# A four-layer hybrid trunk: each inner normalisation in another order, and the product behind it token-major with its first four weight chunks split early

## The chip, the cores and the metric

One core of one Trainium2 chip runs the kernel. The metric is the device time of one execution in microseconds (us); several executions are given by their median.

## The reference, cut to what matters

Two layers, batch 1, 256 tokens, width 2048. Layer 0 mixes tokens by MoBA attention (at 256 tokens one block, so plain causal attention with 16 heads of 128), layer 1 by retention (8 heads, keys of 256, values of 512). Each is followed by a gated feed-forward network of 5632 hidden features with a causal convolution of width 3. After every one of these four stages there is a residual sum and a layer normalisation.

```
for i in range(DEPTH):
    m = moba_mixer(h, ...) if i % 2 == 0 else retention_mixer(h, ...)
    h = layer_norm(ALPHA * h + m, ln_g[i, 0], ln_b[i, 0])
    f = conv_ffn(h, ...)     # (gelu(conv(h @ w_gate)) * conv(h @ w_value)) @ w_out
    h = layer_norm(ALPHA * h + f, ln_g[i, 1], ln_b[i, 1])
# retention: per head  q,k = rope(h @ wq), rope(h @ wk);  v = h @ wv;  g = silu(h @ wg)
#            y = groupnorm((q k^T * decay) v) * g;   m = concat(y) @ wo
```

## The kernel before

**Arithmetic.** Each float32 operand of a large product is split into a rounded part and the rest (hi and lo, both of a type that TensorE takes in one pass), and a product is hi*hi + hi*lo + lo*hi. All weights come as one stream of 912 chunks of 256 rows x 512 columns (512 KB). SyncE loads a chunk into `raw`, a ring of four slots (L268); ScalarE rounds it into `w_hi` (`round_chunk`, its copy is L518); VectorE subtracts into `w_lo` (`split_chunk`, L740); TensorE multiplies. `stream` on ScalarE and VectorE waits for the product of chunk s (the semaphore `products`) and then converts chunk s+4 into the slot that it leaves, with other work hung in by slots. SyncE loads the next raw chunk into a slot when VectorE has split the one in it (`lo_ready`). Slots are counted in turns of four.

**Three forms of product.** Token-major (`multiply_tile`, L282 to L285): a 128 x 128 tile of activations stands in the array and 512 weight columns stream, six matmuls for a chunk and a half t of the tokens (t=0: tokens 0-127, t=1: tokens 128-255), twelve for a chunk. Feature-major (L299 to L303): weights stand and 256 tokens stream, 24 matmuls. Wide (`wide_multiply`, L341 and L344): weights stand and x_hi and x_lo stream together, 512 columns, then the w_lo part with 256: 16 matmuls, used by the up-projections of the feed-forward network.

**Accumulators.** PSUM has four pairs of banks: `acc_a` and `acc_b` (together acc_ab), `acc_c` and `mid` (acc_cm).

**The boundary.** Three inner normalisations stand between stages (stage 1 behind the attention's output product, stage 2 behind the first network, stage 3 behind the retention's output product); a fourth ends the program. At the end of the product ahead of one, the last two chunks (HOLD) do t=0 for both first, signal `first_tile`, and then t=1. VectorE meanwhile does `last_residual` for t=0: the residual sum (L846), the statistics (L852, L855); GpSimd makes 1/sqrt(variance + eps) (L715, L718); then the same for t=1. The normalised rows are made in pieces of 128 x 256 elements, one `center` (L861) and one `scale_shift` (L869) each, in NORM_ORDER, which alternates t=0 and t=1. When both halves of a piece are done, `turn_piece` transposes it on TensorE (L367, four 128 x 128 transposes), ScalarE rounds it into x_hi (L518) and VectorE makes x_lo (L757, `low_x`). `first_product` needs both halves of piece p for its chunk p, so it starts after piece 0 of both halves; the other six pieces are turned between its chunks.

**After the boundary.** Stage 1 and 3: `first_product` is the first gate block of the up-projection, wide, into acc_ab. The value block follows in acc_cm, then they alternate. Stage 2: it is the query/key block of head 0, feature-major, into acc_a; per head then the value block (acc_b, token-major), the gate block (acc_c, token-major) and the next head's query/key block (acc_a, feature-major), with the small steps of the head (scores, values, group norm, transposes L489) hung into them.

## Time and profile before

| what | value |
|---|---|
| median of 3 runs | 2641.39 us (2640.68 to 2641.85) |
| the profiled execution's own time | 2640.04 us |
| its span | 2638.2 us |
| TensorE (PE) busy | 2603.5 us (99%) |
| VectorE (DVE) busy | 1600.7 us (61%) |
| ScalarE (ACT) busy | 1258.8 us (48%) |
| GpSimd (POOL) busy | 15.2 us (1%) |
| mean granted TensorE clock | 0.995 |
| DMA, mean over the span | 187 GB/s |

Times in the trace are us from the start of the span. PEld is TensorE's weight load, which runs beside its matmuls. A granted clock of 1.00 is 2.4 GHz, 0.50 is 1.2 GHz. The profiled execution's own time is 1.8 us over its span and 1.35 us under the median.

### The profile page before, as it was taken

Reading aid. Unit: us, or ns where it says so; the run is one execution under the profiler, and the core shown is the slowest. Engines: PE = TensorE matmul, PEld = TensorE weight load, DVE = VectorE, ACT = ScalarE, POOL = GpSimd, SP = SyncE. Lnnn points to the kernel's source line nnn. Section 1 sums busy time; section 2 is a strip of 40 time slices with the busy share of each in tenths; the row PEclk is TensorE's granted clock in tenths of the full one; section 3 lists DMA queues with packets and bytes.
Section 4 is the critical chain, followed back from the end, with each engine's and each line's share of the span. In section 5 each row is a group of like instructions: output and inputs, shape, how many; then the busy total and the mean of one; then the engine's idle time right before and its main releaser. Section 6 shows DMA issues by size and latency. Waiting matters only on the chain.

```text
span 2638.2 us, 40802 instructions
## 1 busy us (share of the span) xinstructions
PE 2603.5 (99%) x14368; PEld 2265.8 (86%) x14368; DVE 1600.7 (61%) x1842; ACT 1258.8 (48%) x1387; POOL 15.2 (1%) x38
## 2 busy tenths in 40 slices
PE   8999999999999999999999999999999999999998
PEld 8999888888888888888888888888788888888886
DVE  5666657666666654475555555555666666665455
ACT  4444435565656543334444444443365656554332
POOL 0000000000000000000000000000000000000000
PEclk9999999999999999999999999999999999999999
DMA  6555564555555666555555555566455555556554
GB/s 222 175 167 167 176 227 154 191 191 189 187 189 190 202 216 196 191 177 180 171 185 175 176 174 182 178 222 195 156 183 191 191 191 189 193 190 228 195 188 147
DMA packets 136978, 493.78 MB, mean 187 GB/s; under 512 B 15056, under 2 KB 17104, under 8 KB 135888
## 3 DMA queue, kind: packets, MB, share of 16 engines
q1 hardware_dynamic: 133136, 481.49, 55.2%
q10 hardware_dynamic: 3776, 11.37, 1.2%
q8 instruction: 46, 0.75, 0.1%
q14 instruction: 20, 0.16, 0.0%
HBM read 490.70 MB, written 2.10 MB: 187 GB/s over the span
## 4 chain that ended last, share of the span: by engine, by line
PE 98%; DVE 1%; DMA 0%; POOL 0%; issue 0%; ACT 0%; DVEq 0%; POOLq 0%; ACTq 0%
PE acc_ab L341 12%; PE acc_cm L341 12%; PE acc_ab L282 11%; PE acc_ab L284 11%; PE acc_ab L285 11%; PE acc_ab L344 6%; PE acc_cm L344 6%; PE acc_ab L299 5%; PE acc_ab L303 5%; PE acc_ab L301 5%; PE acc_cm L282 3%; PE acc_cm L285 3%; PE acc_cm L284 3%; PE acc_cm L367 1%; PE acc_cm L471 0%; DVE h L861 0%
## 5 line engine op out<-in xcount | busy, mean ns | idle before, releaser
L740 DVE TENSOR_TENSOR w_lo<-raw,w_hi 128x1024 fp32r<-128x1024 f32 x912 | 1106.1, 1223 | 832.2 <-ACT w_hi L518 823.7
L518 ACT ACTIVATE w_hi<-raw 128x1024 fp32r<-128x1024 f32 x912 | 950.1, 1057 | 874.3 <-PE acc_ab L285 468.9
L341 PE MATMUL acc_ab<-x_parts,w_hi 128*128 128x512 f32 x1408 | 493.5, 394 | 0.0
L341 PE MATMUL acc_cm<-x_parts,w_hi 128*128 128x512 f32 x1408 | 489.1, 392 | 0.0
L344 PE MATMUL acc_ab<-x_parts,w_lo 128*128 128x256 f32 x1408 | 395.3, 281 | 0.0
L344 PE MATMUL acc_cm<-x_parts,w_lo 128*128 128x256 f32 x1408 | 394.2, 280 | 0.0
L341 PEld LDWEIGHTS acc_ab<-x_parts,w_hi 128*128 128x128 f32 x1408 | 265.7, 189 | 57.9
L341 PEld LDWEIGHTS acc_cm<-x_parts,w_hi 128*128 128x128 f32 x1408 | 264.3, 188 | 57.8
L299 PE MATMUL acc_ab<-x_parts,w_hi 128*128 128x256 f32 x1024 | 293.1, 286 | 2.1 <-DVE w_lo L740 2.1
L303 PE MATMUL acc_ab<-x_parts,w_lo 128*128 128x256 f32 x1024 | 288.1, 281 | 0.0
L301 PE MATMUL acc_ab<-x_parts,w_hi 128*128 128x256 f32 x1024 | 286.4, 280 | 0.0
L282 PE MATMUL acc_ab<-w_hi,hid_hi 128*128 128x512 f32 x704 | 273.9, 389 | 0.0
L284 PE MATMUL acc_ab<-w_lo,hid_hi 128*128 128x512 f32 x704 | 273.9, 389 | 0.0
L285 PE MATMUL acc_ab<-w_hi,hid_lo 128*128 128x512 f32 x704 | 273.9, 389 | 0.0
L344 PEld LDWEIGHTS acc_ab<-x_parts,w_lo 128*128 128x128 f32 x1408 | 266.7, 189 | 0.0
L344 PEld LDWEIGHTS acc_cm<-x_parts,w_lo 128*128 128x128 f32 x1408 | 265.4, 188 | 0.0
L299 PEld LDWEIGHTS acc_ab<-x_parts,w_hi 128*128 128x128 f32 x1024 | 194.5, 190 | 2.9 <-issue 2.5
L301 PEld LDWEIGHTS acc_ab<-x_parts,w_hi 128*128 128x128 f32 x1024 | 194.7, 190 | 0.5
L303 PEld LDWEIGHTS acc_ab<-x_parts,w_lo 128*128 128x128 f32 x1024 | 193.9, 189 | 0.0
L282 PEld LDWEIGHTS acc_ab<-w_hi,hid_hi 128*128 128x128 f32 x704 | 132.2, 188 | 27.7
L285 PEld LDWEIGHTS acc_ab<-w_hi,hid_lo 128*128 128x128 f32 x704 | 132.2, 188 | 27.5
L284 PEld LDWEIGHTS acc_ab<-w_lo,hid_hi 128*128 128x128 f32 x704 | 132.2, 188 | 27.0
(111 smaller groups left out, 2840.5 us busy)
## 6 DMA issues: line engine op xcount, KB each, us to landing
raw<-in_weights_dram SPq DMA_DIRECT2D x912, 512.0 KB, 3.5
ln_gain<-in_ln_g_dram ACTq DMA_DIRECT2D x4, 1024.0 KB, 7.4
ln_bias<-in_ln_b_dram ACTq DMA_DIRECT2D x4, 1024.0 KB, 11.0
h<-in_x_dram SPq DMA_DIRECT2D x4, 512.0 KB, 8.4
decay_sb<-in_decay_tab_dram ACTq DMA_DIRECT2D x1, 1024.0 KB, 7.4
out_dram<-h SPq DMA_DIRECT2D x4, 256.0 KB, 2.5
out_dram<-h ACTq DMA_DIRECT2D x3, 256.0 KB, 2.5
conv_par<-in_conv_in_dram ACTq DMA_DIRECT2D x1, 352.0 KB, 12.2
```

What stands on the lines that cost most here:

```text
L282: pe.matmul(o, xh[:, kt + k, c], wh[:, k], start=first and k == 0, stop=False, skip_group_check=True)
L284: pe.matmul(o, xh[:, kt + k, c], wl[:, k], start=False, stop=False, skip_group_check=True)
L285: done = pe.matmul(o, xl[:, kt + k, c], wh[:, k], start=False, stop=True, skip_group_check=True)
L299: pe.matmul(o, wh[:, k, c], xh[:, kt + k, :], start=first and k == 0 and f % 2 == 0, stop=False, skip_group_check=True)
L301: pe.matmul(o, wh[:, k, c], xl[:, kt + k, :], start=False, stop=False, skip_group_check=True)
L303: last = pe.matmul(o, wl[:, k, c], xh[:, kt + k, :], start=False, stop=True, skip_group_check=True)
L341: pe.matmul(acc[:, f], wh[:, k, c], x_parts[:, CK * s + k].rearrange("p a n -> p (a n)"), start=s == 0 and k == 0, stop=False, skip_group_ ...
L344: last = pe.matmul(acc[:, f, SEQ:2 * SEQ], wl[:, k, c], x_hi[:, CK * s + k, :], start=False, stop=True, skip_group_check=True)
L367: last = pe.transpose(x_bank(p)[:, f, t * P:(t + 1) * P], h[:, t, p * PIECE + f * P:p * PIECE + (f + 1) * P], ident[:])
L518: return act.activation(o, i, ACT.Copy)
L740: dve.tensor_tensor(wl, raw[:, s], wh.bitcast(F32), ALU.subtract).then_inc(lo_ready, 1)
```

## The change

The normalisation works in eight units of 128 tokens x 512 columns (UNITS, as (t, column block)): both column blocks 0 and 1 of tokens 0-127, then those of tokens 128-255, then the rest alternating. The product ahead holds four chunks, not two, and turns units 0 and 1 between its own last matmuls. The product behind is token-major, into acc_a: tokens 0-127 through its first four chunks, then tokens 128-255 through the same four, then chunk by chunk. Those four chunks would need all ring slots while the held chunks stand there; so they come earlier in the weight stream, ahead of chunk 0, 14 or 12 of the product ahead (stage 1, 2, 3), and are split into the arena, in parts that are free by then. In stages 1 and 3 the token-major result has to be turned back to feature-major: ScalarE copies it to `gate_tok`, TensorE transposes it into acc_b (eight transposes), ScalarE copies that to conv_u. In stage 2 the product behind is now the value block of head 0, and a head's order becomes query/key, gate, next head's value block. Loops around the changed places are partly unrolled.

```diff
...
-NORM_ORDER = [(0, 0)] + [one for p in range(PIECES - 1) for one in ((0, p + 1), (1, p))] + [(1, PIECES - 1)]
-NORMS = len(NORM_ORDER)
+UNITS = [(0, 0), (0, 1), (1, 0), (1, 1), (0, 2), (1, 2), (0, 3), (1, 3)]
+NORMS = len(UNITS)
+CENTERED = [0, 1, 4, 2, 3, 5, 6, 7]
...
+Q_FFN0 = Q_WO + NBLK * XQ + 1
...
+EARLY_WO, EARLY_OUT, EARLY_RWO = 0, 14, 12
+EARLY_TURN = [None, Q_WO + (NBLK - 1) * XQ, Q_OUT0 + OQ + (HCH + EARLY_OUT) // RING,
+              Q_RWO + (NBLK - 1) * RQ + EARLY_RWO // RING]
...
+def position(turn, i, early):
+    i += RING if early is not None and i >= early else 0
+    return turn + i // RING, i % RING
...
+                             1 + RING if s + 1 == early_at else 1)
...
+                        multiply_tile(acc, 1, parts(slot, TOKENS), xh, xl, CK * s, False).then_inc(products, 1)
+                        for step in held.get(chunks - s, ()):
+                            step()
...
+            def turn_unit(stage, u):
+                t, n = UNITS[u]
+                pe.wait_ge(ln_done, NORMS * (stage - 1) + u + 1)
+                if u >= 4:
+                    pe.wait_ge(x_ready, PIECES * stage + u - 3)
+                for f in range(4):
+                    last = pe.transpose(unit_bank(u)[:, f], h[:, t, n * COLS + f * P:n * COLS + (f + 1) * P],
+                                        ident[:])
+                last.then_inc(x_turned, 1)
+            def held_units(stage):
+                return {2: [lambda: turn_unit(stage, 0)], 1: [lambda: turn_unit(stage, 1)]}
+            def early_product(stage, turn, used):
+                turns = {(0, 2): 2, (0, 3): 3, (1, 1): 4, (1, 2): 5}
+                eh, el = early[stage]
+                pe.wait_ge(a_free, used)
+                pe.wait_ge(lo_ready, RING * EARLY_TURN[stage] + RING)
+                for t in range(TT):
+                    for s in range(RING):
+                        pe.wait_ge(x_ready, PIECES * stage + TT * t + s // 2 + 1)
+                        multiply_tile(acc_a, t, (eh[:, s], el[:, s]), x_hi, x_lo, CK * s, s == 0)
+                        if (t, s) in turns:
+                            turn_unit(stage, turns[t, s])
+                for s in range(RING):
+                    kt = CK * (RING + s)
+                    pe.wait_ge(lo_ready, RING * turn + s + 1)
+                    for t in range(TT):
+                        pe.wait_ge(x_ready, PIECES * stage + 4 + s // 2 * TT + t + 1)
+                        last = multiply_tile(acc_a, t, parts(s, TOKENS), x_hi, x_lo, kt, False)
+                        if s == 1 and t == 0:
+                            turn_unit(stage, 7)
+                    last.then_inc(products, 1)
+                    if s == 0:
+                        turn_unit(stage, 6)
...
+            product(Q_WO + XQ, XCH, acc_b, b_free, N_WO, o_hi, o_lo, False)
+            product(Q_WO + 2 * XQ, XCH, acc_a, a_free, N_WO + 1, o_hi, o_lo, False, early_at=XCH)
+            product(EARLY_TURN[1] + 1, XCH, acc_b, b_free, N_WO + 1, o_hi, o_lo, False, held=held_units(1))
...
+                early_product(stage, q_in, n_in)
+                def turn_gate():
+                    pe.wait_ge(conv_copied, 2 * FSTEPS * layer + 1)
+                    for f in range(4):
+                        for t in range(TT):
+                            done = pe.transpose(by_feature(acc_b)[:, f, t * P:(t + 1) * P],
+                                                gate_tok[:, t, f * P:(f + 1) * P], ident[:])
+                    done.then_inc(gate_turned, 1)
+                wide_product(q_in + 1, acc_cm, c_free, nc_in, {1: [turn_gate]})
+                wide_product(q_in + 1 + XQ, acc_ab, a_free, n_in + 1)
...
-                product(turn, XCH, acc_b, b_free, NB_RET + hd, x_hi, x_lo, False, {
+                product(turn, XCH, acc_b, b_free, NB_RET + hd, x_hi, x_lo, True)
+                product(turn + XQ, XCH, acc_c, c_free, NC_RET + hd, x_hi, x_lo, False, {
                     3: [lambda: retention_scores(hd)]})
-                product(turn + XQ, XCH, acc_c, c_free, NC_RET + hd, x_hi, x_lo, False, {
-                    0: [lambda: retention_values(hd)]})
-                return {1: [lambda: retention_turn(hd)]}
+                return {0: [lambda: retention_values(hd)], 5: [lambda: retention_turn(hd)]}
...
+            def round_early(stage, s):
+                act.wait_ge(raw_in[s], 16 * EARLY_TURN[stage] + 16)
+                copy(early[stage][0][:, s], raw[:, s]).then_inc(hi_ready, 1)
+            def early_slots(stage, early_at):
+                return ({early_at - RING: [lambda: round_early(stage, 2), lambda: round_early(stage, 3)]},
+                        {early_at - RING - 1: [lambda: round_early(stage, 0), lambda: round_early(stage, 1)]})
...
+            def early_stream(stage, turn, last):
+                units = {1: [0], 2: [1], 3: [2, 3, 4, 5]}
+                for s in range(RING):
+                    act.wait_ge(products, RING * (turn - 1) + s + 1)
+                    round_chunk(turn, s, TOKENS)
+                    for u in units.get(s, ()):
+                        round_unit(stage, u)
+                stream(turn, RING, {0: [lambda: round_unit(stage, 6)], RING - 1: last},
+                       {0: [lambda: round_unit(stage, 7)]}, then=FEATURES)
...
+                def gate_copy():
+                    act.activation(gate_tok[:], acc_a, ACT.Copy).then_inc(conv_copied, 1)
+                def gate_feature():
+                    act.wait_ge(gate_turned, layer + 1)
+                    copy(conv_u[:], by_feature(acc_b)).then_inc(a_free, 1)
...
+                first = {3: [gate_feature, lambda: gate_start(0)], 5: [lambda: gelu(0)],
+                         XCH - 1: [lambda: conv_first_part(acc_cm)]}
+                stream(q_in + 1, XCH, first, place=FEATURES, then=FEATURES)
...
+            def layer_norm(stage, turn):
+                def middle(u):
+                    center(stage, u, *UNIT_COLS[u])
+                def scaled(u):
+                    scale_shift(stage, CENTERED.index(u), *UNIT_COLS[u])
+                def low(u):
+                    low_unit(stage, u)
                 dve.wait_ge(ln_params_in, 32 * stage)
                 last_residual(stage, 0, first_tile, FIRST_DONE[stage])
...
+                middle(0)
+                middle(1)
+                scaled(0)
+                scaled(1)
+                middle(4)
+                low(0)
+                last_residual(stage, 1, products, RING * turn, wait=False)
+                low(1)
                 dve.wait_ge(ln_mean, TT * stage)
...
+                middle(2)
+                middle(3)
+                scaled(2)
+                scaled(3)
+                low(2)
+                split_chunk(turn, 0, TOKENS)
+                low(3)
+                middle(5)
+                scaled(4)
+                middle(6)
+                scaled(5)
+                low(4)
+                split_chunk(turn, 1, TOKENS)
+                low(5)
+                middle(7)
+                scaled(6)
+                scaled(7)
+                split_chunk(turn, 2, TOKENS)
+                low(6)
+                low(7)
+                split_chunk(turn, 3, TOKENS)
...
+            early_in, early_behind = early_slots(1, XCH)
+            stream(Q_WO + 2 * XQ, XCH, merged(early_in, {
+                XCH - 1: [lambda: residual(1, 2, acc_a, a_free, N_WO + 1)]}), early_behind, early_at=XCH)
+            stream(EARLY_TURN[1] + 1, XCH - RING)
+            layer_norm(1, Q_FFN0)
...
-                stream(turn, XCH, {3: [lambda: decay_scores(hd)]})
-                stream(turn + XQ, XCH, {0: [lambda: group_stats(hd)], 2: [lambda: group_norm(hd)],
-                                        XCH - 1: [lambda: gate_y(hd)]},
-                       behind={0: [lambda: group_mean(hd)]}, then=then)
...
+                stream(turn, XCH, {XCH - 1: [lambda: rotate_qk(hd)]}, place=FEATURES, then=TOKENS)
+                stream(turn + XQ, XCH, {3: [lambda: decay_scores(hd)]})
+                return ({0: [lambda: group_stats(hd)], 2: [lambda: group_norm(hd)], 3: [lambda: gate_y(hd)],
+                         6: [lambda: low_y(hd)]}, {0: [lambda: group_mean(hd)]})
...
+    def with_early(blocks, at, first):
+        return list(blocks[:-1]) + [blocks[-1][:at], first[:RING], blocks[-1][at:], first[RING:]]```

VectorE, from the last splits of the attention's output product into normalisation 1, as it stood before. L740 is a split of a weight chunk, L846 and L852 the residual sum and statistics of one half, L861 a centering, L869 a scaling, L757 the low part of x.

```order
L740 TENSOR_TENSOR w_lo<-raw,w_hi 128x1024 x7
L846 SCALAR_TENSOR_TENSOR h<-h,acc_ab 128x512
L852 BN_STATS ln_stats<-h 128x6
L855 BN_AGGR ln_mv<-ln_stats 128x2
L861 SCALAR_TENSOR_TENSOR h<-h,ln_mv,ln_gain 128x256 x2
L846 SCALAR_TENSOR_TENSOR h<-h,acc_ab 128x512
L852 BN_STATS ln_stats<-h 128x6
L855 BN_AGGR ln_mv<-ln_stats 128x2
L869 SCALAR_TENSOR_TENSOR h<-h,ln_rstd,ln_bias 128x256
```

The two halves' sums stand close together, ahead of all scaling. The same place now (L854 is the split, L978 the sum, L993 the centering, L1001 the scaling, L889 the low part of x):

```order
L854 TENSOR_TENSOR w_lo<-raw,w_hi 128x1024 x5
L978 SCALAR_TENSOR_TENSOR h<-h,acc_ab 128x512
L984 BN_STATS ln_stats<-h 128x6
L987 BN_AGGR ln_mv<-ln_stats 128x2
L993 SCALAR_TENSOR_TENSOR h<-h,ln_mv,ln_gain 128x512 x2
L1001 SCALAR_TENSOR_TENSOR h<-h,ln_rstd,ln_bias 128x512 x2
L993 SCALAR_TENSOR_TENSOR h<-h,ln_mv,ln_gain 128x512
L889 TENSOR_TENSOR x_parts<-acc_cm,x_parts 128x4x128
L978 SCALAR_TENSOR_TENSOR h<-h,acc_ab 128x512
```

The first unit is centred, scaled and turned, and its low part made, ahead of the second half's sum. TensorE at the same place now, from the last six matmuls ahead of the first turned unit (L308 to L311 are the token-major matmuls, L414 the transposes, `early_hi` the early chunks in the arena):

```order
L308 MATMUL acc_ab<-w_hi,o_hi 128x512
L310 MATMUL acc_ab<-w_lo,o_hi 128x512
L311 MATMUL acc_ab<-w_hi,o_lo 128x512
L414 MATMUL acc_cm<-ident,h 128x128 x4
L308 MATMUL acc_ab<-w_hi,o_hi 128x512
L310 MATMUL acc_ab<-w_lo,o_hi 128x512
L311 MATMUL acc_ab<-w_hi,o_lo 128x512
L308 MATMUL acc_ab<-w_hi,o_hi 128x512
L310 MATMUL acc_ab<-w_lo,o_hi 128x512
L311 MATMUL acc_ab<-w_hi,o_lo 128x512
L414 MATMUL acc_cm<-ident,h 128x128 x4
L308 MATMUL acc_ab<-early_hi_81,x_parts 128x512
```

Before, eight transposes in a row stood between the last matmul of one product and the first of the next; now four stand ahead of the last tile and four behind it.

## Rows read from the trace of the kernel before

**Rows 1.** The page: the chain of work that ended last, its shares by engine.
```profile
PE 98%; DVE 1%; DMA 0%; POOL 0%; issue 0%; ACT 0%; DVEq 0%; POOLq 0%; ACTq 0%
```

**Rows 2.** Waits of PE, whole span: who waited for whom, us in total, times, longest.
```profile
PE acc_cm L367 <- DVE h L869: 13.7, 6, 3.5
```

**Rows 3.** Timeline, PE, boundary 1: start, duration, engine, line, operation, [idle before it].
```profile
398.09 0.39 PE L285 MATMUL acc_ab<-w_hi,o_lo 128*128 128x512 f32 x1
402.01 1.11 PE L367 MATMUL acc_cm<-ident,h 128*128 128x128 f32 x4 [3.54 <-DVE h L869]
403.99 1.11 PE L367 MATMUL acc_cm<-ident,h 128*128 128x128 f32 x4 [0.86 <-DVE h L869]
404.76 0.78 PE L341 MATMUL acc_ab<-x_parts,w_hi 128*128 128x512 f32 x1
...
431.13 0.39 PE L341 MATMUL acc_ab<-x_parts,w_hi 128*128 128x512 f32 x1
...
431.48 0.39 PE L341 MATMUL acc_cm<-x_parts,w_hi 128*128 128x512 f32 x1
```

**Rows 4.** Timeline, PE, ends of the products around boundaries 2 and 3.
```profile
1136.54 0.39 PE L285 MATMUL acc_ab<-w_hi,hid_lo 128*128 128x512 f32 x1
...
1169.94 0.28 PE L303 MATMUL acc_ab<-x_parts,w_lo 128*128 128x256 f32 x1
1170.06 0.40 PE L282 MATMUL acc_ab<-w_hi,x_parts 128*128 128x512 f32 x1
...
1888.05 0.39 PE L285 MATMUL acc_ab<-w_hi,y_lo 128*128 128x512 f32 x1
...
1920.63 0.39 PE L341 MATMUL acc_cm<-x_parts,w_hi 128*128 128x512 f32 x1
```

**Rows 5.** Windows, boundary 1: busy (instructions) by engine, granted clock, DMA share, GB/s.
```profile
core 0: us, PE busy (x) PEld busy (x) DVE busy (x) ACT busy (x) POOL busy (x), PEclk, DMA share, GB/s
402.00:408.60 6.60, 5.72 (x20) 4.74 (x21) 6.60 (x15) 1.19 (x2) 0.00 (x0) 0.50 0.01 1
408.60:431.50 22.90, 22.90 (x143) 20.46 (x142) 19.24 (x30) 10.35 (x13) 0.00 (x0) 1.00 0.48 156
```

**Rows 6.** The chain in order of time: transposes between matmuls (start, us, what).
```profile
422.44 0.44 PE acc_cm L367 x4
...
1223.39 0.87 PE acc_cm L489 x8
```

**Rows 7.** Timeline, DVE: two successive splits in a token-major product.
```profile
391.52 1.23 DVE L740 TENSOR_TENSOR w_lo<-raw,w_hi 128x1024 fp32r<-128x1024 f32 x1 [1.49 <-ACT w_hi L518]
...
394.24 1.23 DVE L740 TENSOR_TENSOR w_lo<-raw,w_hi 128x1024 fp32r<-128x1024 f32 x1 [1.49 <-ACT w_hi L518]
```

**Rows 8.** Timeline, DVE, POOL and ACT, normalisation 1.
```profile
395.87 0.69 DVE L846 SCALAR_TENSOR_TENSOR h<-h,acc_ab 128x512 f32<-128x512 f32 x1 [0.40 <-PE acc_ab L285]
...
397.32 0.26 DVE L855 BATCH_NORM_AGGREGATE ln_mv<-ln_stats 128x2 f32<-128x24 f32 x1
...
398.23 0.68 POOL L718 TENSOR_TENSOR ln_rstd<-ln_ve,neg_half 128x1 f32<-128x1 f32 x1
...
403.16 0.60 ACT L518 ACTIVATE x_parts<-acc_cm 128x512 fp32r<-128x512 f32 x1 [3.59 <-PE acc_cm L367]
...
403.86 0.68 DVE L757 TENSOR_TENSOR x_parts<-acc_cm,x_parts 128x512 fp32r<-128x512 f32 x1
```

**Rows 9.** Timeline, DVE, last normalisation: centering and scaling of 512 columns.
```profile
2629.23 0.74 DVE L861 SCALAR_TENSOR_TENSOR h<-h,ln_mv,ln_gain 128x512 f32<-128x512 f32 x1
2629.89 0.74 DVE L869 SCALAR_TENSOR_TENSOR h<-h,ln_rstd,ln_bias 128x512 f32<-128x512 f32 x1
```

**Rows 10.** The tile raw, whole span: instructions (ns min/median/max) and DMA landing.
```profile
L518 ACT ACTIVATE w_hi<-raw x912: 1039/1062/1068, 7.4 to 2615.2; 128x1024 fp32r<-128x1024 f32 x183
L740 DVE TENSOR_TENSOR w_lo<-raw,w_hi x912: 1206/1226/1230, 8.4 to 2616.4; 128x1024 fp32r<-128x1024 f32 x183
...
DMA to landing us min/median/max: 3.0/3.5/9.5
```

**Rows 11.** DMA issues, 340 to 400 us and 1080 to 1136 us: count, KB, median us to landing.
```profile
raw<-in_weights_dram SPq DMA_DIRECT2D x21, 512.0 KB, 4.3
```

More of the change, by code:

```diff
@@ L179, in build_trunk, with early_views @@
             ("rsin", [P, SEQ], F32))
+        def early_views(stage, hi_at, lo_at):
+            return [nc.alloc_sbuf_tensor_at(f"early_{n}{stage}", [P, RING, CK, COLS], F32R, offset=arena_at + at)
+                    for n, at in (("hi", hi_at), ("lo", lo_at))]
+        part = word * KT * SEQ
+        early = [None, early_views(1, 2 * part, 3 * part), early_views(2, 0, word * FT * SEQ),
+                 early_views(3, 0, 2 * part)]
         acc_ab, acc_cm = [ctx.enter_context(nc.psum_tensor(n, [P, 4, COLS], F32)) for n in ("acc_ab", "acc_cm")]
@@ L593, in load_tables @@
                 act.dma_start(mask[:], causal).then_inc(tables_in, 16)
-            stream(Q_ATTN, XCH, behind=merged(x_slots(0), {1: [load_tables]}), place=FEATURES, then=FEATURES)
+            stream(Q_ATTN, XCH, behind=merged(x_slots(), {1: [load_tables]}), place=FEATURES, then=FEATURES)
             with act.Fori(0, GROUPS - 1) as g:
@@ L660, in load_behind_hidden @@
                     load_ln_params(2 * layer + 2)
-                for i in range(NBLK // 2):
-                    slots = merged(behind_value(FSTEPS - 1), {4: [load_behind_hidden]}) if i == 0 else {}
-                    stream(q_out + OQ * i, 2 * HCH - (RING if last and i == NBLK // 2 - 1 else 0), slots,
-                           then=FEATURES if i == NBLK // 2 - 1 and not last else TOKENS)
+                stream(q_out, 2 * HCH, merged(behind_value(FSTEPS - 1), {4: [load_behind_hidden]}))
+                if last:
+                    stream(q_out + OQ, 2 * HCH - RING)
+                else:
+                    stream(q_out + OQ, HCH)
+                    stream(q_out + OQ, HCH - RING, *early_slots(2, EARLY_OUT), at=HCH, early_at=EARLY_OUT)
             ffn(0, Q_FFN0, N_FFN0, NC_FFN0, Q_OUT0, False)
-            for p in range(AHEAD):
-                round_x(2, p)
             def load_ret_tables():
@@ L995, in ffn @@
                 stream(q_out - XQ, XCH, value_block(FSTEPS - 1), place=FEATURES, then=TOKENS)
                 stage = 2 * layer + 2
[L999 to L1007 removed]
+                stream(q_out, HCH, merged(behind_value(FSTEPS - 1), {
+                    HCH - 1: [lambda: residual(stage, 0, acc_a, a_free, n_out)]}))
```

357 lines of the change are left out of this document (171 added, 186 removed).

## The prediction

> **What bounds the kernel now.** I read the chain of waits first: 98% of it is TensorE [rows 1], so a microsecond counts only where TensorE gets it back. Its waits over the whole span come almost all from one place, the transposes at the normalisations, which wait for VectorE's scaling: 13.7 us in six waits [rows 2]. The timeline shows where. The last matmul of the attention's output product starts at 398.09 and its successor could follow 0.23 us later, at 398.32; the first product of the next stage gives its place to the following one at 431.48 [rows 3]. So boundary 1 takes 33.16 us. Boundary 2 runs from 1136.77 to 1170.06, 33.29 us, and boundary 3 from 1888.28 to 1920.63, 32.35 us [rows 4]. In each, TensorE stands for some 3.5 us, then for nearly 1 more [rows 3]. From 402.0 to 408.6 it also works at a granted clock of 0.50, the 1.2 GHz level, after that idle time; from 408.6 on it is back at 1.00 [rows 5]. The busy 5.72 us of the slow stretch would be about half at 2.4 GHz, so the clock costs some 2.9 us beside the idle time.
>
> **Prices.** A token-major chunk (12 matmuls) takes 2.72 us, the distance of two successive splits that follow it [rows 7]; half t of a chunk 1.36. A pair of wide matmuls takes 0.345 to 0.35 us [rows 3], a wide chunk (8 pairs) 2.78. A feature-major matmul takes 0.12 us [rows 4], a chunk of 24 of them 2.88. Four transposes between matmuls cost 0.44 us and eight 0.87 [rows 6]. On VectorE a residual sum to the end of its statistics takes 1.71 us, and GpSimd ends 1/sqrt 1.33 us later [rows 8]; one centering or scaling of 512 columns 0.66 us [rows 9]; the high part of a unit on ScalarE 0.60, the low part on VectorE 0.68 [rows 8]; a weight chunk 1.06 on ScalarE and 1.23 on VectorE [rows 10].
>
> **Walk through the new boundary.** Count from T, the end of the last half t=0. TensorE then has four halves t=1, up to T+5.44. VectorE: sum and statistics from T+0.27 to 1.98, centering of units 0 and 1 to 3.4 (1/sqrt is there at 3.3), scaling to 4.1 and 4.75. Unit 0 is ready at about 4.2, when TensorE has done three halves (4.08): it waits 0.1, turns it (to 4.65), does the last half (6.0) and turns unit 1 (6.45). ScalarE and VectorE have both parts of unit 0 ready at 6.2, so the early product begins at 6.45 without idle time. VectorE takes the second half's sum at 6.3, ends its statistics at 8.0, makes low unit 1 until 8.7, centres and scales units 2 and 3 until 10.65 and 11.3. TensorE needs low unit 1 at 9.2 and scaled unit 2 at 10.5: again about 0.1 us late. Unit 3 is turned by 13.0, low unit 2 is there at 12.7. Units 4 and 5 are scaled at 15.75 and 17.1, TensorE asks at 15.7 and 17.7. Units 6 and 7 come at 20.8 and 21.5, over a microsecond ahead; the split of ring slot 3 ends at 27.1 and is wanted at 28.5. The product ends at T+31.2, which is 25.8 us after T+5.44: eight chunks at 2.72 are 21.8, eight turned units at 0.44 are 3.5, waits are 0.5.
>
> **The sum.** Each boundary shrinks to 25.8: by 7.4, by 7.5 and by 6.5 us, together 21.4. In stages 1 and 3 the wide block is replaced by a token-major one; that is already in the 25.8. Turning the gate back costs eight transposes in each, 2 x 0.87 = 1.7 us; its two copies on ScalarE are hidden, since the transposes stand 5.5 us behind the product's end and a copy of 1024 columns takes about 1.06. In stage 2 the form of the first block changes from feature-major to token-major, but over the stage the number of each form is the same (8 query/key, 16 others), so the 8 x 0.16 = 1.3 us which the boundary gains is paid back in head 0. Left: 21.4 - 1.7 - 1.3 = 18.4 us. Retention's small steps move to later slots, with more room than they had; TensorE waits for none of them now, and the moved ones each keep at least two chunks (5.4 us) to their reader, so I cost them at nothing. VectorE loses two sums of the gate's halves. The number of weight chunks, loads and splits is unchanged (912).
>
> **The four early chunks** must pass through the raw ring while TensorE lives on the four ring chunks, 10.9 us of work. Let X be the moment when the product of chunk e-5 ends (e is the first chunk behind the early ones). VectorE splits e-1 until X+2.4 and the early ones until 3.6, 4.8, 6.0; the load of e starts at 3.6. With a landing of 4.3 us, the median of the loads around boundaries 1 and 2 [rows 11], e is split at X+10.2 and wanted at 10.9. The last early chunk is loaded from 2.4, split at 9.1, and only then its raw slot takes e+3, split at 15.7. In stages 1 and 2 that is wanted at 19.0 or later. In stage 3 e is the first held chunk, and the halves t=0 eat the ring at twice the speed: e+3 is wanted at X+15.0, so TensorE waits about 0.75 us. The bounds: with the shortest landing, 3.0 us, nothing waits; the longest, 9.5 us [rows 10], at every one of these loads would cost 7.2, 7.2 and 11.2 us. I take the median of these windows, since the longest is one load beside megabytes of parameters.
>
> For the handoffs at units 0, 2 and 4, which I found within 0.1 us of TensorE's demand, I add 0.5 us a boundary (one late row of VectorE): between nothing and 2 us. So 18.4 - 0.75 - 1.5 = 16.1 us. The profiled execution (2640.04) would take 2623.9; it is 1.35 under the median of the runs, so the median goes to 2625.3, say 2625.
>
> **Against the change** speaks one question: do transposes keep TensorE's clock up? Now they run in groups of four between matmuls at the full clock: 0.44 us at 422.44 [rows 6], granted clock 1.00 [rows 5]. The Trainium skill, page TensorE: Matmul & The Clock Gate, Part 4 (PE-mode transpose), says that transpose-mode work does not count as busy for the clock the way matmuls do; by it, the new boundary with its transposes beside short waits could fall to 1.2 GHz, and the total would be rival 2's; the trace so far has the turned pieces at the full clock.
>
> **The rivals.**
> 1. *VectorE stays late.* The chain of sum, centering, scaling and low parts has no slack at units 2 and 4. If its steps take 0.1 us more each over the some twenty from T+6.3, TensorE waits 2 us more a boundary, 6 in all: 2631. For it: three handoffs within 0.1 us, each through three engines. Against: every step has a row of the same size. It also covers that the change does only part of what it says and a stall of 2 us remains.
> 2. *The clock falls all the same.* At 1.2 GHz over a stretch as now, 2.9 us a boundary are lost: 2634. For it: the slow stretch now begins with the transposes. Against: only idle times of some 3.5 us precede the slow stretch now, and the new ones are a tenth of that.
> 3. *The ring runs dry: slower.* Early chunks and the serial pair of loads behind them starve TensorE. With landing L the waits sum to about 2 x (2L - 11.8) + (2L - 7.8) = 6L - 31.4; they reach 18.4 at L = 8.3 us, and at the longest landing of 9.5 the time is 2641.4 - 18.4 + 25.6 = 2649. For it: landings of 9.5 exist. Against: the median there is 4.3.
> 4. *Within 0.2%.* Rivals 1 and 3 in part, 13 us lost: about 2638.
>
> **The numbers.** My forecast 66%, rival 1 20%, rival 2 5%, rival 4 5%, rival 3 2%; 2% for a saving beyond the sum. About 0.2% (5.3 us) is what a measurement of this kernel can tell from no change, so faster means under 2636.1. Forecast, rivals 1 and 2 and the larger saving lie there, 0.93; within, 0.05; slower, 0.02. The range takes the sum with no wait at all and some 2 us more (2621) up to between rivals 1 and 2 (2633): the forecast, most of rival 1, leaving out rivals 3, 4 and half of 2.
>
> **What would show it.** Right: no idle of TensorE over 0.5 us at the three boundaries; 25.8 us, give or take 1, from the last t=1 matmul's end (transposes of units 0 and 1 counted in) to the next block's first; granted clock 1.00 there; a group of eight transposes in the second chunk of the value block; TensorE's waits in total under 10 us. Wrong: waits of the token-major matmuls for `w_lo` ahead of or in the held chunks (rival 3), transposes of units 2 or 4 waiting over 1 us for VectorE (rival 1), 0.4 us matmuls at a clock of 0.50 (rival 2), or new waits inside the retention's heads.

## The result, and the profile of the changed kernel

Over 15 runs each the kernel before took 2641.5 us (2640.0 to 2643.23) and the changed one 2635.2 us (2627.19 to 2643.62): ratio 0.9968, 95% interval 0.9961 to 0.9976. It is faster, by 6.3 us where 16.1 were forecast, and outside the forecast range. The changed kernel's times do not scatter evenly. They form three groups 8 us apart: six at 2627.2 to 2629.6, eight at 2635.0 to 2637.3, one at 2643.6. The profiled execution (2629.62 us, span 2627.8) is of the lowest group, so its trace can show only part of what is missing from the median.

The page, busy time by engine and the shares of the chain that ended last:

```profile
PE 2601.2 (99%) x14320; PEld 2255.9 (86%) x14320; DVE 1592.8 (61%) x1792; ACT 1196.5 (46%) x1338; POOL 15.6 (1%) x38
...
PE 94%; DVE 2%; DMA 1%; ACT 1%; issue 1%; POOL 0%; DVEq 0%; SPq 0%; ACTq 0%; POOLq 0%
```

TensorE's waits over the whole span (line, releaser: us in total, times, longest):

```profile
PE acc_cm L395 <- DMA h<-in_x_dram: 6.0, 1, 6.0
PE acc_ab L308 <- DVE w_lo L854: 3.4, 6, 1.8
PE acc_ab L325 <- DVE w_lo L854: 2.1, 1, 2.1
PE acc_ab L374 <- DVE w_lo L854: 1.4, 2, 0.7
PE acc_ab L308 <- DVE o_lo L940: 1.1, 1, 1.1
PE acc_cm L414 <- DVE h L1001: 0.5, 1, 0.5
```

The 13.7 us at the normalisations [rows 2] are down to 0.5. What stands out now is waits for `w_lo`, the low part of a weight chunk: 3.4 us at L308 and 1.4 at L374. The timeline of TensorE at boundary 1, with the marks of boundaries 2 and 3 (to be read against [rows 3, 4]):

```profile
397.84 0.39 PE L311 MATMUL acc_ab<-w_hi,o_lo 128*128 128x512 f32 x1
398.74 0.66 PE L414 MATMUL acc_cm<-ident,h 128*128 128x128 f32 x4 [0.52 <-DVE h L1001]
...
400.62 0.60 PE L414 MATMUL acc_cm<-ident,h 128*128 128x128 f32 x4
400.98 0.48 PE L308 MATMUL acc_ab<-early_hi,x_parts 128*128 128x512 f32 x1
...
425.87 0.39 PE L374 MATMUL acc_cm<-x_parts,w_hi 128*128 128x512 f32 x1
...
431.42 1.03 PE L514 MATMUL acc_ab<-ident,gate_tok 128*128 128x128 f32 x8
...
1133.48 0.39 PE L311 MATMUL acc_ab<-w_hi,hid_lo 128*128 128x512 f32 x1
...
1160.94 0.29 PE L325 MATMUL acc_ab<-x_parts,w_hi 128*128 128x256 f32 x1
...
1880.21 0.39 PE L311 MATMUL acc_ab<-w_hi,y_lo 128*128 128x512 f32 x1
...
1907.67 0.39 PE L374 MATMUL acc_cm<-x_parts,w_hi 128*128 128x512 f32 x1
```

The walk can be checked on it. Each row of L311 is the last matmul of the third half t=1. At boundary 1 its successor could follow at 398.07, which is T+4.08, so T is 393.99 and T+5.44 is 399.43. The value block begins at 425.87, 26.44 us later. The same reckoning gives 25.87 us at boundary 2 (from 1135.07) and 25.87 at boundary 3 (from 1881.80). The forecast was 26.3 for each, 25.8 and 0.5 for handoffs. Only unit 0 of boundary 1 is late. The chain that ends in it:

```profile
394.25 0.69 DVE L978 SCALAR_TENSOR_TENSOR h<-h,acc_ab 128x512 f32<-128x512 f32 x1 [3.12 <-PE acc_ab L311]
396.88 0.95 POOL L832 TENSOR_TENSOR ln_rstd<-ln_ve,neg_half 128x1 f32<-128x1 f32 x1
397.93 1.42 DVE L1001 SCALAR_TENSOR_TENSOR h<-h,ln_rstd,ln_bias 128x512 f32<-128x512 f32 x2 [0.52 <-POOL ln_rstd L832]
```

GpSimd is done at 397.8, 3.8 us behind T, where the walk had 3.3: VectorE and behind it TensorE stand for 0.52 us. Units 1 to 7 and the whole early product run without idle time. The granted clock and the work in a stretch of the boundary and in two of the gate and value products (the columns as in [rows 5]):

```profile
core 0: us, PE busy (x) PEld busy (x) DVE busy (x) ACT busy (x) POOL busy (x), PEclk, DMA share, GB/s
397.00:410.00 13.00, 12.48 (x64) 9.98 (x62) 11.57 (x18) 5.26 (x7) 1.58 (x3) 1.00 0.05 10
480.00:880.00 400.00, 400.00 (x2309) 352.59 (x2308) 270.97 (x328) 216.64 (x252) 0.00 (x0) 1.00 0.56 189
1960.00:2360.00 400.00, 400.00 (x2309) 351.55 (x2308) 270.70 (x325) 217.77 (x254) 0.00 (x0) 1.00 0.57 189
```

The clock of 0.50 [rows 5] is gone; it is 1.00 at boundaries 2 and 3 as well (windows 1130 to 1145 and 1876 to 1890). So the boundaries gave what they should, and the loss must be elsewhere. In this execution it begins with three places. Two are in the second gate block, the third block of the up-projection, once in each network (here the first of them), where TensorE stands for a weight chunk; one is at a down-projection:

```profile
462.69 0.28 PE L377 MATMUL acc_ab<-x_parts,w_lo 128*128 128x256 f32 x1
463.67 0.50 PE L374 MATMUL acc_ab<-x_parts,w_hi 128*128 128x512 f32 x1 [0.70 <-DVE w_lo L854]
...
925.51 0.47 PE L308 MATMUL acc_ab<-w_hi,hid_hi 128*128 128x512 f32 x1 [1.76 <-DVE w_lo L854]
```

What VectorE and ScalarE did ahead of 463.67:

```profile
438.05 1.03 ACT L589 ACTIVATE conv_u<-acc_ab 128x1024 f32<-128x1024 f32 x1 [1.72 <-PE acc_cm L377]
439.11 2.08 ACT L715 ACTIVATE conv_g<-conv_u,conv_par 128x256 f32<-128x256 f32 x4
...
446.70 1.28 ACT L738 ACT_TABLE_LOAD   x1 [3.62 <-DVE conv_g L1095]
...
456.83 1.23 DVE L854 TENSOR_TENSOR w_lo<-raw,w_hi 128x1024 fp32r<-128x1024 f32 x1 [2.10 <-ACT w_hi L589]
457.97 3.24 DVE L1095 SCALAR_TENSOR_TENSOR conv_v<-conv_u,conv_par,conv_v 128x255 f32<-128x255 f32 x8
461.25 1.23 DVE L1108 TENSOR_TENSOR conv_v<-conv_v,conv_g 128x1024 f32<-128x1024 f32 x1
462.39 1.22 DVE L854 TENSOR_TENSOR w_lo<-raw,w_hi 128x1024 fp32r<-128x1024 f32 x1
```

The gate's copy, first tap, other taps and GELU (the convolution is made of three taps, one product for each shift of the tokens) stand at chunks 3 to 5 of the first value block, since the gate has to be turned first; in the loop they stood at chunks 0 to 2. ScalarE waits 3.62 us at GELU for VectorE's taps, so the weight conversions behind it are late. The value block's own steps (taps 3.24 us, product 1.23) follow before either engine has caught up, and the split that TensorE wants at 462.8 starts at 462.39 and ends at 463.6.

### The profile page after: what moved, and what is told of

Same layout as the page of the kernel before. It is cut to its first block, busy times and chain, and to the rows that moved or that the text cites. A ratio compares the mean times of both kernels' runs of the same rounds, so it can differ in the third digit from the quotient of the medians.

```text
span 2627.8 us, 40288 instructions
## 1 busy us (share of the span) xinstructions
PE 2601.2 (99%) x14320; PEld 2255.9 (86%) x14320; DVE 1592.8 (61%) x1792; ACT 1196.5 (46%) x1338; POOL 15.6 (1%) x38
## 4 chain that ended last, share of the span: by engine, by line
PE 94%; DVE 2%; DMA 1%; ACT 1%; issue 1%; POOL 0%; DVEq 0%; SPq 0%; ACTq 0%; POOLq 0%
PE acc_cm L374 12%; PE acc_ab L308 11%; PE acc_ab L311 11%; PE acc_ab L310 11%; PE acc_ab L374 10%; PE acc_cm L377 6%; PE acc_ab L377 5%; PE acc_ab L325 5%; PE acc_ab L329 5%; PE acc_ab L327 5%; PE acc_cm L311 3%; PE acc_cm L308 3%; PE acc_cm L310 3%; DMA raw<-in_weights_dram 1%; ACT w_hi L589 1%
## 5 line engine op out<-in xcount | busy, mean ns | idle before, releaser
L854 DVE TENSOR_TENSOR w_lo<-raw,w_hi 128x1024 fp32r<-128x1024 f32 x900 | 1092.1, 1223 | 836.4 <-ACT w_hi L589 832.3
L589 ACT ACTIVATE w_hi<-raw 128x1024 fp32r<-128x1024 f32 x900 | 938.9, 1056 | 922.1 <-PE acc_ab L311 449.0
L374 PE MATMUL acc_cm<-x_parts,w_hi 128*128 128x512 f32 x1408 | 489.4, 391 | 0.0
L374 PE MATMUL acc_ab<-x_parts,w_hi 128*128 128x512 f32 x1280 | 444.9, 392 | 1.4 <-DVE w_lo L854 1.4
L377 PE MATMUL acc_cm<-x_parts,w_lo 128*128 128x256 f32 x1408 | 393.6, 280 | 0.0
L377 PE MATMUL acc_ab<-x_parts,w_lo 128*128 128x256 f32 x1280 | 357.8, 280 | 0.0
L374 PEld LDWEIGHTS acc_cm<-x_parts,w_hi 128*128 128x128 f32 x1408 | 264.3, 188 | 58.3
L325 PE MATMUL acc_ab<-x_parts,w_hi 128*128 128x256 f32 x1024 | 291.4, 285 | 2.1 <-DVE w_lo L854 2.1
L329 PE MATMUL acc_ab<-x_parts,w_lo 128*128 128x256 f32 x1024 | 287.5, 281 | 0.0
L374 PEld LDWEIGHTS acc_ab<-x_parts,w_hi 128*128 128x128 f32 x1280 | 240.2, 188 | 55.1 <-DVE w_lo L854 2.0
L308 PE MATMUL acc_ab<-w_hi,hid_hi 128*128 128x512 f32 x704 | 274.1, 389 | 2.2 <-DVE w_lo L854 2.2
L310 PE MATMUL acc_ab<-w_lo,hid_hi 128*128 128x512 f32 x704 | 273.9, 389 | 0.0
L311 PE MATMUL acc_ab<-w_hi,hid_lo 128*128 128x512 f32 x704 | 273.9, 389 | 0.0
L377 PEld LDWEIGHTS acc_cm<-x_parts,w_lo 128*128 128x128 f32 x1408 | 265.1, 188 | 0.1
L377 PEld LDWEIGHTS acc_ab<-x_parts,w_lo 128*128 128x128 f32 x1280 | 241.0, 188 | 0.0
L325 PEld LDWEIGHTS acc_ab<-x_parts,w_hi 128*128 128x128 f32 x1024 | 193.6, 189 | 3.0 <-issue 2.5
L327 PEld LDWEIGHTS acc_ab<-x_parts,w_hi 128*128 128x128 f32 x1024 | 194.0, 189 | 0.5
L329 PEld LDWEIGHTS acc_ab<-x_parts,w_lo 128*128 128x128 f32 x1024 | 193.3, 189 | 0.0
L308 PEld LDWEIGHTS acc_ab<-w_hi,hid_hi 128*128 128x128 f32 x704 | 132.1, 188 | 30.3 <-issue 3.0
L310 PEld LDWEIGHTS acc_ab<-w_lo,hid_hi 128*128 128x128 f32 x704 | 132.2, 188 | 27.4
L311 PEld LDWEIGHTS acc_ab<-w_hi,hid_lo 128*128 128x128 f32 x704 | 132.2, 188 | 27.4
## 6 DMA issues: line engine op xcount, KB each, us to landing
raw<-in_weights_dram SPq DMA_DIRECT2D x912, 512.0 KB, 4.0
h<-in_x_dram SPq DMA_DIRECT2D x4, 512.0 KB, 8.5
```

The source lines that it names most:

```text
L308: pe.matmul(o, xh[:, kt + k, c], wh[:, k], start=first and k == 0, stop=False, skip_group_check=True)
L310: pe.matmul(o, xh[:, kt + k, c], wl[:, k], start=False, stop=False, skip_group_check=True)
L311: done = pe.matmul(o, xl[:, kt + k, c], wh[:, k], start=False, stop=True, skip_group_check=True)
L325: pe.matmul(o, wh[:, k, c], xh[:, kt + k, :], start=first and k == 0 and f % 2 == 0, stop=False, skip_group_check=True)
L327: pe.matmul(o, wh[:, k, c], xl[:, kt + k, :], start=False, stop=False, skip_group_check=True)
L329: last = pe.matmul(o, wl[:, k, c], xh[:, kt + k, :], start=False, stop=True, skip_group_check=True)
```

## The experiments

The first question was where the 8 us between the groups go. Three theories were put to the first four kernels: the parameter loads of the normalisation (2 MB beside the weight stream), the early chunks' way through the raw ring, and the instruction fetch of a longer program.

**1. The same kernel again**, no edit, to profile another execution.

> The changed kernel, unaltered: its 15 times fall into three groups, 6 at 2627 to 2630, 8 at 2635 to 2637, one at 2644, some 8 us apart, where the kernel before stays within 3.3 us. Both theories expect the groups again. Parameter theory (the 2 x 1 MB loads of the normalisation's parameters hold up weight chunks): a profile of a slow execution shows TensorE waiting some 8 to 10 us for w_lo in a down-projection, near 925 or 2405 us. Early-chunk theory: it shows that wait at 370, 1110 or 1870 us, where the early chunks are split. Fetch theory (longer unrolled code): an idle TensorE or ScalarE with no releaser.

Measured: 2628.7 us (runs 2635.78, 2627.44, 2627.73, 2636.47, 2628.7), ratio 0.9956 (0.9942 to 0.997). The profile is of the 2635.78 execution, of the upper group. TensorE's waits for `w_lo` in it, but for the 2.1 us at L325, which stand there as before:

```profile
PE acc_ab L308 <- DVE w_lo L854: 1.6, 3, 1.0
PE acc_ab L374 <- DVE w_lo L854: 1.4, 2, 0.7
...
```

In sum they are shorter than in the lower group's trace, and no other wait is over 6.2 us, the load of x at the start. No wait of 8 us exists, and none of the three theories holds in the form stated. The 8 us are inside busy time, which only a count per window shows (same columns as above; the window of 480 to 880 stands first):

```profile
480.00:880.00 400.00, 400.00 (x2310) 352.58 (x2309) 271.01 (x327) 216.71 (x252) 0.00 (x0) 1.00 0.57 189
1960.00:2360.00 400.00, 400.00 (x2267) 349.81 (x2265) 266.77 (x322) 210.88 (x245) 0.00 (x0) 1.00 0.56 185
```

Both windows are 100% busy at a granted clock of 1.00, and the second does 43 matmuls fewer. A count takes in what the window's edges cut, so the time of a pair (512 and 256 columns) is better read from the starts: successive matmuls of L374 start 346.7 ns apart in the one and 353.3 in the other, 1.9% more. Over the 1280 pairs of a loop that is 8.4 us. The instructions of L374 between 2000 and 2300 us agree, first in the changed kernel's first trace:

```profile
L374 PE MATMUL acc_cm<-x_parts,w_hi x444: 391/391/391, 1999.7 to 2286.3; 128*128 128x512 f32 x148
```

and in this one (ns, min/median/max):

```profile
L374 PE MATMUL acc_cm<-x_parts,w_hi x442: 397/397/397, 2000.0 to 2291.5; 128*128 128x512 f32 x148
```

There is next to no scatter: in both windows of the first trace and in the first window here the matmuls of L374 take 391 to 393 ns, in the slow windows (the second here, and those of experiments 4 and 8) always 397. The pace changes at the wait in the second network:

```profile
1943.06 0.28 PE L377 MATMUL acc_ab<-x_parts,w_lo 128*128 128x256 f32 x1
1944.03 0.50 PE L374 MATMUL acc_ab<-x_parts,w_hi 128*128 128x512 f32 x1 [0.70 <-DVE w_lo L854]
...
1944.48 0.40 PE L374 MATMUL acc_ab<-x_parts,w_hi 128*128 128x512 f32 x1
```

Ahead of the wait a matmul of 512 columns takes 0.39 us, behind it 0.40, to the end of the loop of wide products.

**2. Parameters of 512 columns only.**

```diff
-                act.dma_start(ln_gain[:], ln_g[stage - 1].partition_broadcast(P)).then_inc(ln_params_in, 16)
-                act.dma_start(ln_bias[:], ln_b[stage - 1].partition_broadcast(P)).then_inc(ln_params_in, 16)
+                c = slice(0, COLS)
+                act.dma_start(ln_gain[:, c], ln_g[stage - 1][c].partition_broadcast(P)).then_inc(ln_params_in, 16)
+                act.dma_start(ln_bias[:, c], ln_b[stage - 1][c].partition_broadcast(P)).then_inc(ln_params_in, 16)
...
-                                         in1=ln_gain[:, c], op0=ALU.subtract, op1=ALU.mult).then_inc(ln_part, 1)
+                                         in1=ln_gain[:, 0:c.stop - c.start], op0=ALU.subtract, op1=ALU.mult).then_inc(ln_part, 1)
...
```

The kernel leaves out the other 1536 columns of gain and bias and uses the first 512 in their place, so its output is not the reference's; only its time is of use. The same holds for experiment 3.

> The changed kernel with only the first 512 columns of gain and bias loaded (256 KB each in place of 1 MB) and used for all columns. Parameter theory: the groups vanish, all times at 2626 to 2628, no wait for w_lo at the down-projections (1.76 and 0.44 us in the profile of the change). Early-chunk and fetch theories: the groups stay, median near 2635.

Measured: 2628.6 us (2626.94, 2628.6, 2635.06, 2635.14, 2625.86), ratio 0.996 (0.9946 to 0.9974). Its trace has no wait at the down-projections, and the groups stay, so the parameter loads are not the cause of the 8 us. That they cause the 1.76 us is not shown by this experiment alone, since experiment 1's trace has none of these waits either, with the loads whole.

**3. The same edit in the kernel before.**

> The kernel before with the same cut of the parameter loads. Parameter theory: no difference (within 1 us of 2641), since its ring survived the loads: ScalarE waited 6.0 and 6.9 us for a weight chunk there and TensorE nothing. Other theories say nothing else; a gain over 1 us would mean that the loads cost the kernel before too.

Measured: 2640.88 us over ten runs (2640.0 to 2643.45), ratio 0.9998 (0.9988 to 1.0007). No difference, and no second group 8 us up.

**4. The whole parameters, in quarters two chunks apart.**

```diff
+            def load_ln_part(stage, q):
+                c = slice(q * D // 4, (q + 1) * D // 4)
...
+                return {first + 2 * q: [lambda q=q: load_ln_part(stage, q)] for q in range(4)}
...
-                dve.wait_ge(ln_params_in, 32 * stage)
+                dve.wait_ge(ln_params_in, 128 * stage)
```

> The changed kernel with each parameter row loaded in quarters of 256 KB, gain and bias, two chunks apart. Parameter theory: at most 0.5 MB stands ahead of a weight chunk (about 1.3 us at the 400 GB/s seen there), so the groups vanish and the time is 2626 to 2628. Early-chunk and fetch theories: the groups stay, median near 2635.

Measured: 2627.97 us (2634.93, 2627.5, 2626.58, 2627.97, 2636.09), ratio 0.9954 (0.994 to 0.9968). No wait at the down-projections, and the groups stay. Its profile is of the 2634.93 execution, and here the first loop is the slow one (the window of 1960 to 2360 has 2310 matmuls):

```profile
480.00:880.00 400.00, 400.00 (x2266) 349.81 (x2265) 265.89 (x320) 211.66 (x246) 0.00 (x0) 1.00 0.56 186
```

With all first theories down, a new one: each of the two waits of 0.70 us stands just ahead of a loop, and the pace of the loop is drawn anew as TensorE resumes. It says that a kernel without these waits has no groups, and that such a wait in the kernel before brings a run of 8 us more. Four more kernels test it and the size of the boundary's terms.

**5. The gate's steps one chunk earlier.** The chunk numbers are those at which ScalarE's and VectorE's streams take the steps in.

```diff
-                first = {3: [gate_feature, lambda: gate_start(0)], 5: [lambda: gelu(0)],
+                first = {2: [gate_feature, lambda: gate_start(0)], 4: [lambda: gelu(0)],
...
-                stream(q_in + 1, XCH, {4: [lambda: gate_taps(0)], XCH - 1: [
+                stream(q_in + 1, XCH, {3: [lambda: gate_taps(0)], XCH - 1: [
```

> The changed kernel with the first gate's steps one chunk earlier in the value block (copy and first tap at chunk 2, taps at 3, GELU at 4, in place of 3, 4, 5). The profiles of the change show why: the up-projection's loop runs either at 346.7 ns a pair of wide matmuls or at 353.3, and keeps it to its end; both profiles with a slow loop, and all with a fast one, have a wait of 0.70 us of TensorE for w_lo in the gate block just ahead of the loop. Stall theory (the pace is drawn anew when TensorE resumes after a wait): with the wait gone, no slow loops, all times near 2626. Loop theory (the pace is drawn at the loop's entry, whatever was ahead): the groups stay, a slow loop in about a quarter of cases, median near 2628 to 2635.

Measured: 2624.78 us (2624.31, 2624.78, 2626.75, 2625.21, 2624.64), ratio 0.9938 (0.9924 to 0.9951). TensorE's waits:

```profile
PE acc_cm L395 <- DMA h<-in_x_dram: 6.0, 1, 6.0
PE acc_ab L325 <- DVE w_lo L854: 2.1, 1, 2.1
...
PE acc_ab L308 <- DVE w_lo L854: 0.8, 3, 0.3
PE acc_cm L414 <- DVE h L1001: 0.5, 1, 0.5
```

The row of L374 is gone, the windows hold 2309 and 2310 matmuls, and five runs lie within 2.5 us. The median is 10.4 us under that of the 15 runs of the changed kernel and 3.9 under that of experiment 1; medians of groups depend on which of them the runs fell into, and the lowest group itself (2627.2 to 2629.6) is some 3 us higher than this kernel.

**6. Both mendings**, 4 and 5 together.

> The earlier gate steps and the parameters in quarters together. Stall theory: 2624 to 2626 in every run, since the waits of 1.8 and 0.4 us at the down-projections go as well. Loop theory: 2624 or 2632, by groups.

Measured: 2625.76 us (2626.01, 2625.95, 2625.76, 2625.76, 2624.91), ratio 0.9939 (0.9925 to 0.9952). It has no groups either, and nothing beyond experiment 5: where the gate's steps are early enough, loading the parameters in quarters gives nothing that these runs can tell.

**7. The kernel before, with a stall on purpose.** Four reductions of h that nothing reads, on VectorE behind the last split of the first block of each network. No other step is moved.

```diff
+                def pause():
+                    for k, n in enumerate((D, D, D, D // 2)):
+                        dve.wait_ge(maxed, TT * HEADS + 4 * layer + k)
+                        dve.tensor_reduce(row_max[:, 0:1], h[:, 0, 0:n], AX_X, ALU.max).then_inc(maxed, 1)
...
```

> The kernel before with 7.5 us of needless reductions on VectorE at the end of each first up-projection block, so that TensorE waits some 1 to 2 us for w_lo at the start of the loop. Stall theory: slow loops appear in some executions, times at 2642 to 2646 and 8 to 9 us above that (346.7 against 353.3 ns over 10 passes of 128 pairs twice is 17 us less one block, at most 17 us for both loops). Loop theory: no groups, 2642 to 2646 in all.

Measured: 2649.17 us (2649.29, 2648.75, 2649.49, 2647.68, 2657.14, 2649.04), ratio 1.0033 (1.0021 to 1.0045). The pause was stronger than meant: it made two waits in each network, 5.9 us in all. The two of the second network, with a matmul behind each:

```profile
1939.35 0.50 PE L341 MATMUL acc_cm<-x_parts,w_hi 128*128 128x512 f32 x1 [1.71 <-DVE w_lo L740]
...
1939.81 0.40 PE L341 MATMUL acc_cm<-x_parts,w_hi 128*128 128x512 f32 x1
...
1943.64 0.50 PE L341 MATMUL acc_cm<-x_parts,w_hi 128*128 128x512 f32 x1 [1.20 <-DVE w_lo L740]
...
1944.80 0.39 PE L341 MATMUL acc_cm<-x_parts,w_hi 128*128 128x512 f32 x1
```

They account for most of what the lower runs (some 2649) lie above the 2642 to 2646 that was expected. The rows show the theory at work, in an execution of the lower group: TensorE runs at the quicker pace up to the first wait, at the slower one (starts 353.3 ns apart) between the two, and at the quicker one again behind the second. Here the next break came after a chunk, so it cost nothing to speak of. One run of six stands 8 us above the others, as one slow loop would make it; its trace was not taken. No execution of the kernel before did so without the pause: 40 runs of it beside the changed kernel and its experiments, and the ten of experiment 3.

**8. Units 0 and 1 turned together**, ahead of the last held chunk, so that unit 0 need not be early.

```diff
-                return {2: [lambda: turn_unit(stage, 0)], 1: [lambda: turn_unit(stage, 1)]}
+                return {1: [lambda: turn_unit(stage, 0), lambda: turn_unit(stage, 1)]}
```

> The changed kernel with units 0 and 1 both turned behind the last held matmul instead of unit 0 ahead of it. By my walk unit 0's low part is then made only after 6.6 us, the second half's sum a microsecond later, and the early product starts about 1 us later: TensorE idles 1 us at its start and up to 1 us more at unit 2, so the fast executions lie 3 to 6 us above the change's fast ones (2627.7). The granted clock stays at 1.00 if an idle time of 1 to 2 us does not lower it; otherwise 3 us a boundary more. If VectorE's chain is not what binds, nothing changes.

Measured: 2631.58 us (2639.57, 2630.82, 2631.46, 2631.6, 2631.58), ratio 0.9961 (0.9947 to 0.9974). The four lower runs are 3.8 us over the lower group of experiment 1 (2627.7). The transposes wait for nothing now, and the early product waits for the parts of unit 0 instead:

```profile
399.12 1.03 PE L414 MATMUL acc_cm<-ident,h 128*128 128x128 f32 x8
401.22 0.47 PE L308 MATMUL acc_ab<-early_hi,x_parts 128*128 128x512 f32 x1 [1.07 <-DVE x_parts L889]
```

There are three such waits, 3.2 us together. The fifth run is 8 us higher, as the waits of 0.70 us are still there.

**The slow loops counted.** An execution has two loops, and one slow loop is 8 us. Read from the times so, of the loops behind a wait of 0.70 us, 10 of 30 were slow in the 15 runs of the changed kernel, and 7 of 40 in experiments 1, 2, 4 and 8: together 17 of 70, 24%. Of the 20 loops of experiments 5 and 6, without the wait, none was; at 24% each that would happen by chance once in 240 times (0.76 to the 20th is 0.4%); if the 24% is taken as uncertain too, and one asks how often all 17 slow loops would fall among these 70 of the 90, it is 0.8%. Of the 100 loops of the kernel before and of experiment 3 none was, and of the 12 of experiment 7 one. In the traces, 3 of the 10 waits of 0.70 us (two in each of five kernels) and 1 of the 4 waits of experiment 7 began a slow stretch.

**The two paces are older than the change.** The kernel before has them too, in stretches too short to show in the groups. In its gate block of boundary 1, between two groups of transposes and without any wait:

```profile
416.59 0.40 PE L341 MATMUL acc_ab<-x_parts,w_hi 128*128 128x512 f32 x1
...
419.06 0.60 PE L367 MATMUL acc_cm<-ident,h 128*128 128x128 f32 x4
419.85 0.39 PE L341 MATMUL acc_ab<-x_parts,w_hi 128*128 128x512 f32 x1
```

In the traces of the kernel before and of experiments 3 and 7, 6 of the 30 stretches of a chunk between two such groups at full clock run at the slower pace. The feature-major product of the attention has two paces as well: three times in each of the ten traces it has 216 matmuls in a row, and 6 of these 30 rows take 120.4 ns a matmul, the other 24 take 117.1, all at a granted clock of 1.00. At the slower pace such a row of 216 costs 0.7 us more. So a slow stretch can begin where one kind of matmul gives way to another, too, without idle time. What the wait of 0.70 us adds is a break with a loop of 8 us at stake behind it. The loops without a wait begin behind transposes, and none of those 120 was slow; why that break is harmless and the one between the pieces is not stays open.

## Why the prediction was wrong, point by point

- **What bounds the kernel, and the boundary's new length: right.** The three take 26.44, 25.87 and 25.87 us, 78.2 in all, against 3 x 26.3 = 78.9. The 0.5 was put down to late rows of VectorE at units 0, 2 and 4. It came at boundary 1 alone and at unit 0, through GpSimd, whose addition (0.68 us) and power function (0.95) end 1.86 us behind the statistics where 1.33 was taken. At boundaries 2 and 3 no handoff waits, and units 2 and 4 were in time everywhere. The sign "no idle over 0.5 us" was missed by 0.02.
- **The clock: right.** It is 1.00 at all three boundaries [rows 5 had 0.50]. Rival 2 is out, and with it the reading of the Trainium skill's sentence on transposes that would have made it come true: groups of four or eight transposes beside idle time of 0.52 us, in experiment 8 of 1.07, left the clock at 1.00.
- **The gate turned back: right in place.** The eight transposes stand in the second chunk of the value block, at 431.42, without a wait. The next wide matmul starts 0.79 us later and takes some 0.09 more than usual to its successor, so the 0.87 of [rows 6] holds.
- **The early chunks: right in size, not in place.** In stage 3 TensorE waits 0.17, 0.45 and 0.27 us, 0.89 in all against 0.75. But the walk put one wait at the fourth held chunk, and these stand at the first three, at 1869.45, 1871.56 and 1873.50; that the sums agree is in part luck. In stages 1 and 2 none was forecast. The profiled execution has one of 0.30 us (0.96 in experiment 1's profile) in stage 1, at the first chunk behind the early ones. Rival 3 is out.
- **The moved small steps: this step failed.** For turning the gate back the prediction added the eight transposes and put everything else at nothing: the gate's two copies on ScalarE were called hidden, and that first tap, taps and GELU have to go to later chunks behind them has no term at all. (Retention's moved steps, costed at nothing since each keeps two chunks to its reader, did not wait.) It looked at whether the transposes and copies have time and not at the weight stream that runs on the same two engines. Copy, tap, taps and GELU at chunks 3 to 5 come too close to the value block's own steps, and the chunk in between is 0.70 us late, once in each network. That costs directly two distances of 0.98 us where 0.12 is usual, 1.7 us. In the changed kernel it also opens every loop to the slow pace: a third of the loops of the 15 runs, 8 us each, about 5 us in the mean and one whole step of 8 us in the median, as 9 runs of 15 had at least one.
- **The parameter loads: not in the sum.** In the profiled execution the down-projections wait 1.76 and 0.44 us. At the first of them five chunks landed in a median of 10.6 us (8.4 in the same stretch of the kernel before), as two loads of 1 MB went beside them. With the same loads the four chunks beside them landed in 9.5 to 10.3 us in experiment 8, with a wait of 0.38, and in 9.2 to 9.6 and 8.9 to 9.8 in experiments 1 and 5, with no wait; with the small loads of experiment 2 in 6.0 to 6.9, with none. So the wait goes with the landing time, and the loads lengthen that; but it comes in some executions only, and with one trace each the experiments do not show what making the loads smaller saves.

One more sign that the prediction named missed. TensorE's waits in total were to be under 10 us and are 14.5: 9.2 of them stand at the start of the program and at the attention's end and were in the kernel before, so the sign could hardly come true.

With only the failed step undone the kernel takes 2624.78 us, where the forecast was 2625. The rest of the sum is thereby shown to hold as a whole, and the last tenths are luck. The span of experiment 5 is 15.7 us under the one before (2622.5 against 2638.2). The boundaries give 98.8 - 78.2 = 20.6 us, where 21.4 - 1.5 = 19.9 was forecast; everything else costs 4.9, where 1.7 + 1.3 + 0.75 = 3.8 was. From the profiled execution (2629.62) to that of experiment 5 (2624.31) 5.3 us go. The waits named account for 1.7 + 1.9 + 0.5 = 4.1 of them, and 1.0 us stands already ahead of the attention's output product (its first wait ends at 330.73 and at 329.71), where the two kernels are the same. The result lies near rival 1's and rival 4's numbers, but neither is what happened: VectorE is not late at the normalisations, and the ring does not run dry at the early chunks.

What stays open is what sets the pace when TensorE resumes. It is not the granted clock, and not the number or the kind of instructions. A wait or a change of the kind of matmul gives the occasion, but only one time in four or five does a slow stretch follow. A direct test with waits of different lengths ahead of one loop was not made.

## What to carry to other kernels

When a step moves, ask not only who reads it but what is behind it on its engine: a weight stream on the same engine has less room than the step's own reader. The price here was a wait of 0.7 us and, behind one such wait in four, a loop that ran 8 us longer. A product's pace can change without a wait and at full clock, so compare the number of matmuls in equal windows, not only idle and busy time. When the times of a kernel fall in groups at a fixed distance, profile one execution of each group before explaining the median.

## What the runs showed of the hardware that was not expected

- The loop of wide products runs at one of two paces, 346.7 or 353.3 ns a pair, both at a granted clock of 1.00 with TensorE 100% busy. Durations are 391 to 393 or 397 ns for 512 columns. In the three traces that caught a slow loop (experiments 1, 4 and 8) it began at a wait of 0.70 us. The feature-major product has two paces as well, 117.1 and 120.4 ns a matmul. In the stretches read the pace holds until the next wait or change of the kind of matmul.
- Idle time of 0.52, 0.70 and 1.07 us, and in experiment 7 of 1.71, did not bring the clock down in the stretches read (granted 1.00); the stretch behind the 3.5 us of the kernel before was at 0.50 [rows 3, 5]. The Trainium skill, page TensorE: Matmul & The Clock Gate, Part 4 (PE-mode transpose), says that transpose-mode work does not count as busy for the clock the way matmuls do; here 32 transposes a boundary among matmuls went by with no trace of it.
- GpSimd's power function on 128x1 took 0.95 us at 396.88, where 0.68 us stood in the row of before [rows 8]. Over both traces its eight instances in each at the normalisations lie between 0.55 and 0.95 us, so one row is a poor price for it. What sets its time was not tried.
